# A hybrid decoder layer on eight cores: the next chunk's input prepared inside the selected branch and transposed by DMA, weights kept as bf16, and their loads spread over three queues

**Trace summary.** The page is one execution under the profiler, slowest core; times in us unless marked ns, Lnnn a source line. Parts: engine busy times, 40 slices in busy tenths (PEclk is TensorE's granted clock), DMA queues, the critical chain, the costliest instruction groups (busy, mean ns, idle before and its releaser), DMA issues.

```text
span 3167.0 us, 48144 instructions; the slowest of 8 cores (3129.8 to 3167.0 us)
## 1 busy us (share of the span) xinstructions
PE 2461.3 (78%) x17968; PEld 1317.3 (42%) x18304; DVE 1538.7 (49%) x3592; ACT 1526.1 (48%) x3115; POOL 502.0 (16%) x1063
## 2 busy tenths in 40 slices
PE   0766889488966799677996679966699677898687
PEld 0443445244533355334553345533455344554333
DVE  3475663657344752547425483254732457421542
ACT  0253355234642366335763257732577525787321
POOL 2112201210022100211002110021100220101221
PEclk9878999798988899788997889988899788999899
DMA  9736656765567455573555725567145571455576
GB/s 186 132 59 119 116 92 109 162 110 99 103 151 128 76 87 101 145 136 61 93 94 146 135 55 92 89 155 140 41 81 88 136 133 20 87 88 82 125 127 126
DMA packets 120105, 340.88 MB, mean 108 GB/s; under 512 B 32192, under 2 KB 38976, under 8 KB 119744
## 3 DMA queue, kind: packets, MB, share of 16 engines
q0 software_dynamic: 74464, 264.20, 49.4%
q1 hardware_dynamic: 45408, 73.58, 7.6%
HBM read 577.78 MB, written 16.78 MB: 188 GB/s over the span
## 4 chain that ended last, share of the span: by engine, by line
PE 61%; DVE 19%; DMA 7%; issue 5%; ACT 4%; POOL 3%; SPq 0%; DVEq 0%; ACTq 0%
PE psb L143 35%; PE pss L143 15%; PE pso L143 9%; DMA WA<-wa 5%; DVE TH L123 3%; DVE H L115 2%; ACT junk L151 2%; POOL RS L115 2%; DMA KC<-KS 1%; PE psb L147 1%; DVE OXA L119 1%; DVE YATT L115 1%; DVE UTBF L115 1%; POOL WB L103 1%; DVE part L115 1%
## 5 line engine op out<-in xcount | busy, mean ns | idle before, releaser
L151 ACT ACTIVATE P<-pss 128x512 bf16<-128x512 f32 (+1 forms) x1728 | 896.4, 529 | 432.2 <-PE pss L143 401.3
L143 PE MATMUL psb<-UTBF,WB 128*128 128x512 bf16 (+1 forms) x3264 | 907.2, 382 | 15.4 <-DVE UTBF L115 6.6
L103 POOL DMA_DIRECT2D WB<-wb x368 | 199.7, 545 | 1535.7 <-PE psb L143 1518.9
L143 PE MATMUL pss<-QS,KE 128*128 128x512 bf16 (+3 forms) x1085 | 392.3, 362 | 19.0 <-ACT P L151 18.1
L143 PEld LDWEIGHTS psb<-UTBF,WB 128*128 128x128 bf16 x3392 | 296.6, 99 | 224.4 <-issue 11.6
L143 PE MATMUL psb<-WB,AT 128*128 128x512 bf16 x1363 | 379.3, 382 | 6.7 <-DVE UTBF L111 3.2
L143 PEld LDWEIGHTS pso<-VV,P 128*128 128x128 bf16 x4224 | 274.5, 98 | 239.4 <-issue 5.9
L143 PE MATMUL pso<-VV,P 128*128 128x65 bf16 x4224 | 314.9, 194 | 4.1 <-ACT P L151 3.1
L123 DVE SCALAR_TENSOR_TENSOR TH<-TH,psb 128x512 f32<-128x512 f32 x176 | 120.8, 686 | 341.3 <-ACT TH L151 341.2
L151 ACT ACTIVATE junk<-psb 128x512 bf16<-128x512 f32 x192 | 114.4, 596 | 254.1 <-PE psb L143 251.6
L123 DVE SCALAR_TENSOR_TENSOR TH<-psb,RS,gpost_s 128x512 f32<-128x512 f32 x160 | 119.5, 747 | 182.1 <-POOL RS L115 174.6
(11 more groups left out here) (173 smaller groups left out, 3226.2 us busy)
## 6 DMA issues: line engine op xcount, KB each, us to landing
WB<-wb POOLq DMA_DIRECT2D x368, 512.0 KB, 5.7
WA<-wa POOLq DMA_DIRECT2D x124, 512.0 KB, 7.0
XT<-x SPq DMA_DIRECT2D x32, 512.0 KB, 6.7
H<-x SPq DMA_DIRECT2D x32, 512.0 KB, 5.8
out<-H SPq DMA_DIRECT2D x32, 512.0 KB, 4.1
gpost_s<-gpost SPq DMA_DIRECT2D x24, 512.0 KB, 9.5
WB<-wm POOLq DMA_DIRECT2D x8, 512.0 KB, 24.9
QS<-RO SPq DMA_DIRECT2D x128, 32.0 KB, 7.0
```

What stands on the lines that cost most here:

```text
L103: return self.carry(self.eng.dma_start(**k))
L143: return self.carry(self.eng.matmul(*a, **k))
L151: return self.carry(self.eng.activation(**k))
```

**Old kernel.**

- time, median of 3 runs: 3180.65 us
- profiled execution: 3168.09 us, span 3167.0 us (cores 3129.8 to 3167.0)
- granted TensorE clock, mean: 0.902
- PE busy: 2461.3 us (78%), 17968 matmuls
- DVE busy: 1538.7 us (49%)
- ACT busy: 1526.1 us (48%)
- POOL busy: 502.0 us (16%)
- DMA queue of GpSimd: 264.20 MB, 49.4% of 16 engines' span
- hardware DMA queue: 73.58 MB, 7.6%
- HBM read: 577.78 MB

**Task.**

```python
u = rmsnorm(h, norm_mix_pre)
proj = u @ w_in       # conv gates and input (3 x 512), q (512), k/v cmp, slc, win (6 x 128), branch gates (24)
y_conv = short_conv_mixer(bg, cg, xin, conv_w)              # gated, 3 taps
y_att = nsa_mixer(...)   # per block of 128 queries, 8 heads of 64 in 2 groups, three branches:
    # cmp: k and v of 32 tokens (stride 16) through w1, silu, w2; softmax; importance of 64-token blocks
    # slc: the 16 best of 64 blocks by importance; softmax over their tokens
    # win: softmax over the last 512 tokens
    # o = gate0 * o_cmp + gate1 * o_slc + gate2 * o_win
mixed = concat([rmsnorm(y_conv, norm_conv_out), rmsnorm(y_att, norm_attn_out)])
h = h + rmsnorm(mixed @ w_out, norm_mix_post)
hn = rmsnorm(h, norm_x_pre)                                  # cross attention, 4 heads, 256 memory tokens
h = h + rmsnorm(cross_attention(hn @ w_q_x, rmsnorm(mem, norm_mem) @ w_kv_x) @ w_o_x, norm_x_post)
hn = rmsnorm(h, norm_ffn_pre)
g, up = split(hn @ w_gate_up)                                # width 2816
h = h + rmsnorm((silu(g) * up) @ w_down, norm_ffn_post)
```

**Patch.**

- The norm stages are split: "sq" (square and sum on ScalarE, root on GpSimd), "unit" (scaling on VectorE), "turn" (transposition) and "gain".
- For chunk c+1 these stages stand among the scores and values of chunk c's selected branch. The transposition of this input is a DMA issued by SyncE from UA to UT, and the gain is applied in place by eight VectorE operations.
- The first load of each weight is converted by GpSimd as before; SyncE then stores the bf16 tile to HBM. Later loads read that copy: WB's are issued by SyncE, WA's by ScalarE.
- The bias stages of the compression weights ("hb") stand beside the first use of the same weights and share their loads; wide constants, the first WB loads and the residual's loads are issued later in the first chunk; the projections of k_cmp and v_cmp come first in a chunk.
- The selection ("pick", "bias") works on four tiles of 128 queries at once; filler weights ("rest", which no engine acts on) are added behind heads; the posts of an output projection and of the last norm have stages of their own, and squares and posts stand among the matmuls.

```diff
@@ -199,58 +204,66 @@
         out.append((w, stage))
 
     if c == 0:
-        add(2.5, "unit", "a", 0, 0)
-        add(2.5, "unit", "a", 0, 1)
-        for kv in range(2):
-            for hc in range(2):
-                add(1.0, "hb", kv, hc)
-    add(0.5, "angles", c)
-    add(1.0, "turn", "a", c, 0)
-    add(1.0, "unit", "a", c, 2)
-    add(1.0, "turn", "a", c, 1)
-    add(1.0, "unit", "a", c, 3)
-    add(1.5, "turn", "a", c, 2)
-    add(2.5, "turn", "a", c, 3)
-    for blk in ("k1", "k2", "kc", "vc", "qa1", "qa2"):
+        for tt in range(4):
+            add(1.0, "sq", "a", 0, tt)
+            add(0.5, "unit", "a", 0, tt)
+            add(0.5, "turn", "a", 0, tt)
+            add(0.5, "gain", "a", 0, tt)
+    add(0.2, "angles", c)
+    for blk in ("kc", "vc"):
         add(8 * MM_US, "proj", c, blk)
-        if blk in ("k2", "qa2"):
-            add(0.0, "rope", c, ("k2", "qa2").index(blk))
+    for tt in range(4):
+        add(1.1, "vg", c, tt)
+    for blk in ("k1", "k2"):
+        add(8 * MM_US, "proj", c, blk)
+    add(0.0, "rope", c, 0)
     for hc in range(2):
+        if c == 0:
+            add(0.5, "hb", 0, hc)
         add(0.8, "hid", c, 0, hc)
+    for blk in ("qa1", "qa2"):
+        add(8 * MM_US, "proj", c, blk)
+    add(0.0, "rope", c, 1)
+    for hc in range(2):
+        if c == 0:
+            add(0.5, "hb", 1, hc)
+        add(0.8, "hid", c, 1, hc)
 ...
-    between = [(4 + i, (0.2, ("pick", c, 0, i))) for i in range(4)]
+    between = [(7, (0.8, ("pick", c, 0)))]
     out.extend(branch("cmp", c, between))
-    between = [(4, (0.2, ("bias", c, 0, tt))) for tt in range(4)]
-    between += [(4 + i, (0.2, ("pick", c, 1, i))) for i in range(4)]
-    between += [(1, (0.2, ("bias", c, 1, tt))) for tt in range(4)]
+    between = [(4, (1.5, ("bias", c, 0))), (5, (0.8, ("pick", c, 1))), (0, (1.5, ("bias", c, 1)))]
     out.extend(branch("win", c, between))
-    out.extend(branch("slc", c))
-    add(1.5, "unit", "ya", c, 0)
-    add(1.5, "unit", "ya", c, 1)
-    add(0.5, "turn", "ya", c, 0)
-    add(1.0, "unit", "ya", c, 2)
-    add(0.5, "turn", "ya", c, 1)
-    add(1.0, "unit", "ya", c, 3)
-    add(0.5, "turn", "ya", c, 2)
+    slc = branch("slc", c)
+    ahead = []
     if c + 1 < n:
-        add(0.5, "unit", "a", c + 1, 0)
-    add(0.5, "turn", "ya", c, 3)
-    if c + 1 < n:
-        add(0.5, "unit", "a", c + 1, 1)
+        for tt in range(4):
+            at = 0.3 + 0.15 * tt
+            ahead += [(at, (0.8, ("sq", "a", c + 1, tt))), (at + 0.05, (0.5, ("unit", "a", c + 1, tt))),
+                      (at + 0.09, (0.45, ("turn", "a", c + 1, tt))), (at + 0.12, (0.5, ("gain", "a", c + 1, tt)))]
+    for i, stage in enumerate(slc):
+        while ahead and ahead[0][0] * len(slc) <= i:
+            out.append(ahead.pop(0)[1])
+        out.append(stage)
+    for tt in range(4):
+        add(0.6, "sq", "ya", c, tt)
+        if tt > 0:
+            add(0.4, "unit", "ya", c, tt - 1)
+        if tt > 1:
+            add(0.3, "turn", "ya", c, tt - 2)
+            add(0.3, "gain", "ya", c, tt - 2)
+    add(0.6, "unit", "ya", c, 3)
+    add(0.6, "turn", "ya", c, 2)
+    add(0.3, "gain", "ya", c, 2)
+    add(0.6, "turn", "ya", c, 3)
+    add(0.3, "gain", "ya", c, 3)
 ...
+                if tt > 0 and (hf, q) == (1, 0):
+                    add(0.0, "post", i, c, tt - 1)
+                if tt > 1 and (hf, q) == (0, 1):
+                    add(0.0, "sq", kind, c, tt - 2)
+                if tt > 1 and (hf, q) == (1, 1):
+                    add(0.0, "unit", kind, c, tt - 2)
+    add(1.0, "sq", kind, c, 2)
+    add(1.0, "turn", kind, c, 0)
+    add(0.5, "post", i, c, 3)
+    add(0.5, "gain", kind, c, 0)
+    add(1.5, "unit", kind, c, 2)
+    add(1.0, "sq", kind, c, 3)
+    add(1.0, "turn", kind, c, 1)
+    add(0.5, "gain", kind, c, 1)
+    add(1.5, "unit", kind, c, 3)
+    add(1.0, "turn", kind, c, 2)
+    add(0.5, "gain", kind, c, 2)
+    add(1.0, "turn", kind, c, 3)
+    add(2.0, "gain", kind, c, 3)
 ...
+    keep_d = dict(wa=nc.dram_tensor("keep_a", [N_A, 128, 2048], BF16).ap(), wb=nc.dram_tensor("keep_b", [N_B, 128, 2048], BF16).ap())
 ...
+    slot_next = {}
     for use, n in slot_end.items():
-        slot_ends.setdefault(n, []).append(use)
+        name, i = slot_at[use]
+        if i + ahead[name] < len(slot_order[name]):
+            slot_next.setdefault(n, []).append(slot_order[name][i + ahead[name]])
+    kept = set()
+    first_loads = [use for name in "AB" for use in slot_order[name] if not (slot_source(name, use) in kept or kept.add(slot_source(name, use)))]
+    first_load = set(first_loads)
 ...
+        def pe_bias(c, g):
+            pt = pe_bank(O, "sel", c, g)[:, :].bitcast(BF16)
+            pe.wait_ge(*ev.at("picked", c, g, 3))
+            for tt in range(4):
+                ins = pe.transpose(pt[:, tt * 128:(tt + 1) * 128], nbq[:, tt, :], ident[:])
+            ins.then_inc(*ev.up("pe_turn", "turned", "sel", c, g))
 ...
+        def act_load(q, use):
+            name, i = slot_at[use]
+            array, row = slot_source(name, use)
+            q.wait_ge(*ev.at("kept", array, row))
+            w_ready(q, use)
+            q.dma_start(out=w_of(*use)[:, :], in_=keep_d[array][row]).then_inc(*ev.up("kept_w%s_slot%d" % (name, i % ahead[name]), "w", *use, by=16))
 ...
+            for n, (stage, *a) in enumerate(order):
+                for use in slot_next.get(n - 2, ()):
+                    if use not in first_load and slot_at[use][0] == "A":
+                        act_load(act, use)
 ...
+        def w_ready(eng, use):
+
+            name, i = slot_at[use]
+            if i >= ahead[name]:
+                before = slot_order[name][i - ahead[name]]
+                eng.wait_ge(*ev.at("w_used", *before))
+                if before in first_load and slot_source(name, before)[0] != "wm":
+                    eng.wait_ge(*ev.at("kept", *slot_source(name, before)))
+
+        def pool_load(use):
+
+            name, i = slot_at[use]
             array, row = slot_source(name, use)
-            pool.dma_start(out=buf[:, :], in_=w_d[array][row]).then_inc(*ev.up("w%s_slot%d" % (name, n % len(W[name].bufs)), "w", *use, by=16))
+            w_ready(pool, use)
 ...
+            for use in slot_order["A"][:NA]:
+                pool_load(use)
             pool.memset(POWER[:], -0.5).then_inc(*ev.up("pool_mean", "power"))
             pool.wait_ge(*ev.at("power"))
-            for dst, src in ((KE[0][64:128, :], ewide_d), (KE[1][0:64, :], ewide_d), (tri[:], tri_d), (cmpb[:], cmpb_d), (VCMP[:].rearrange("p j g e -> p (j g e)"), vinit_d),
-                             (WG[:], krows(wg_d)), (W2K[:], krows(w2k_d)), (W2V[:], krows(w2v_d))):
+            for dst, src in ((WG[:], krows(wg_d)), (W2K[:], krows(w2k_d)), (W2V[:], krows(w2v_d)), (tri[:], tri_d), (cmpb[:], cmpb_d),
+                             (VCMP[:].rearrange("p j g e -> p (j g e)"), vinit_d)):
                 pool.dma_start(out=dst, in_=src).then_inc(*ev.up("cast_more", "cast_more", by=16))
             for n, (stage, *a) in enumerate(order):
-                for use in slot_ends.get(n, ()):
-                    pool_load("A" if use in slot_order["A"] else "B")
-                if stage == "unit":
+                for use in slot_next.get(n, ()):
+                    if use in first_load:
+                        pool_load(use)
+                if stage == "rope" and a == [0, 1]:
+                    for use in slot_order["B"][:NB]:
+                        pool_load(use)
+                if stage == "csum" and a[0] == 0:
+                    for dst in (KE[0][64:128, :], KE[1][0:64, :]):
+                        pool.dma_start(out=dst, in_=ewide_d).then_inc(*ev.up("cast_wide", "cast_wide", by=16))
 ...
+        def sp_turn(kind, c, tt):
+            sp.wait_ge(*ev.at("unit", kind, c, tt))
+            if c > 0 and tt == 0:
+                sp.wait_ge(*ev.at("mm", "conv", c - 1, 3, 2))
+            sp.dma_start_transpose(out=UT[:, :, tt * 128:(tt + 1) * 128], in_=UA.of(kind, c, tt)[:, :]).then_inc(*ev.up("ut_tile%d" % tt, "turned", kind, c, tt, by=16))
+
+        def sp_keep(use):
+            name, i = slot_at[use]
+            array, row = slot_source(name, use)
+            sp.wait_ge(*ev.at("w", *use))
+            sp.dma_start(out=keep_d[array][row], in_=w_of(*use)[:, :]).then_inc(*ev.up("kept_%s%d" % (name, i % ahead[name]), "kept", array, row, by=16))
 ...
+            stored_uses = set()
+            for n, (stage, *a) in enumerate(order):
+                for use in slot_next.get(n, ()):
+                    if use not in first_load and slot_at[use][0] == "B":
+                        act_load(sp, use)
+                for name, use in slots_of((stage, *a)):
+                    if use in first_load and use not in stored_uses and slot_source(name, use)[0] != "wm":
+                        stored_uses.add(use)
+                        sp_keep(use)
+                if stage == "csum" and a[0] == 0:
+                    sp_gpost(0, 0)
```

(105 more changed lines are left out.)

75 lines of the change are left out of this document (19 added, 56 removed).

**Outcome.** New time over old: 0.958, so faster.

| | before | changed |
|---|---|---|
| time, median | 3187.64 us (4 runs, 3178.78 to 3238.28) | 3050.73 us (4 runs, 3043.04 to 3059.09) |
| ratio, 95% interval | | 0.958 (0.9534 to 0.9626) |
| span profiled | 3167.0 us | 3052.0 us |
| first output projection starts | 247.2 us | 279.3 us |
| from there to that of the eighth chunk | 2687.3 us | 2538.7 us |

The account below looks back on a forecast made before the run. TensorE was taken to bound the kernel, busy 2,461 of 3,167 us. Terms of 210, 70, 40 and 30 us sum to 350 us, less about 100 us back, giving 2,930 us, range 2,820 to 3,080 us.

Parts of the forecast that it names:

- The seams: Between chunks: preparing the next input inside the selected branch, transposed by DMA, takes 30 us off the path at seven seams, 210 us.
- such waits: Waits behind the removed ones (yatt turns, cosine tables, the selection's result) becoming the last wait; part of about 100 us back.
- The 706 us: TensorE's time not busy with matmuls, of 3,167 us: waits said to gather at the opening and the seams between chunks.
- Transposing by DMA: At the fourth chunk's seam TensorE's transposes of the next input take 4.1 us; DMA takes them off the path.
- The opening: Start of the kernel: compression bias stages, large constants and dense weights move behind the first projections, about 40 us off.
- Copies and queues: Weight loads: separate queues and bf16 sources give 10 us at each of seven seams, 70 us; storing copies lengthens the first chunk.
- The named wait, on WA: TensorE's wait once per chunk, 16.6 us, for a weight of the attention ring.
- The spreading of squares and posts: Dense stages: spreading squares, gains and posts takes about a third of TensorE's 85.4 us of waits for UB, 30 us.
- The slow side: DMA transposes delay dense weights: 32 stopping TensorE 12 us each end near 3,260 us; chance 0.05 for slower by over 2%.

**Why the time fell inside the range and the reasons did not hold.**

The forecast was 2,930 us, a gain of 250; measured were 3,051 us and 4.2%, some 134 us, inside the range and about half of the forecast gain. The main cause of the measured 4.2% is two things of nearly equal size, and the preparation of the next input is neither. Against the kernel before, the re-cut stages alone (split norms and posts, the opening, the order of the projections, the selection by four tiles, TensorE's transposes at the seam, all weights from f32) measured 0.9748, about 80 us less. The bf16 copies with loads by SyncE and ScalarE on top measured 0.9487, another 83 us. Moving the preparation into the selected branch, with TensorE's transposes, then measured 0.9497: nothing. Transposing there by DMA, which is the changed kernel, measured 0.958: 26 us given back by the ratios, 36 by the times (3,014 to 3,051).

- **The seams were to give 210 us, because the waits for the next input and its transposes leave the path.** This step failed. The row was right, 25.8 us of waits at one seam, and those waits did go: in the kernel before with only this part changed, TensorE's waits for the normalised tiles fell from 188.1 to 65.4 us. But the time fell by 0.5%, 15 us. Behind them stood waits that had run in their shadow: for the rotation of the keys (19.9 to 88.2 us) and for the move of the compression keys (19.7 to 52.9 us). At the fourth seam, where the next input had been waited for 25.8 us, TensorE now waited 13.3 us for the rotation and 6.5 us for the move. I had named such waits and put 100 us on them for the whole change; on this part alone 102 us came up where 123 had gone. At the fourth seam of the changed kernel the last to end were the sine and cosine tables of the new chunk: VectorE's steps for them stand behind the last norm of the attention output and ran from 1307.1 to 1314.7 us, and TensorE stood 8.5 us until ScalarE had taken the cosine and emptied a PSUM tile. Another order of projections did not free them: with it added the kernel took 3,193 and 3,199 us, and with the old order put back the changed kernel took 3,047 and 3,057 us. With all else changed and TensorE transposing at the seam, it waited 77.2 us on the normalised tiles behind the opening and 33.4 on the tile that waits for the tables; in the changed kernel, with DMA transposes in the branch, these were 54.7 and 70.1. A kernel with the tables computed earlier was not run.
- **The 706 us in which TensorE is not busy were said to gather at the opening and the seams.** Only in part. Of the waits before, 248 us are on tiles that stages inside the chunks hand to each other: the normalised tokens of the dense side 85.4, the attention values' scratch tile `part` 82.7, the softmax's exponentials P 35.3, the cross attention's output OXA 28.4 and the dense side's scratch TH 16.5 us. And 706 is too large, as 336 matmuls are missing from that trace (17,968 against 18,304 weight loads); with all 18,304 the kernel with the preparation alone was busy for 2,508 us.
- **Transposing by DMA takes 4 us a chunk off TensorE.** It does, and costs more. With DMA transposes the first chunk's output projection started at 279.3 us, with TensorE's at the seam at 243.5. The transposes make nearly all of this and the place little, as with DMA transposes at the seam it started at 275.5. In the opening the four tiles go one by one, a transpose and its gains ahead of the next scaling, so that the first projection started at 56.7 us and not at 41.2; in the first chunk's short branch VectorE waited 25.5 us for four transposes, and the attention values with it. In later chunks the branch is long enough to hide them: VectorE waited another 103 us for them, but TensorE waited 3.9 us on `part` behind the first chunk, against 23.8 in it. At a seam they are not hidden: 31.5 us of waiting per seam when the preparation stood there with DMA transposes, and 3,154 and 3,156 us in all. That run alone suggests that the place is worth 100 us; the run with TensorE's transposes at the seam showed that the place only hides a cost that the change itself had brought. The rate of the transfer does not explain the loss. The Trainium skill, "Advanced Engine Details and Errata", section "X-Bar Transpose (TRN2)", says that transposing DMAs are as fast as regular ones. By the time to landing the trace does not contradict it: 256 KB transposed landed in 4.8 us (median of 32), and of plain loads issued by the same engine 256 KB, one row spread over 128 partitions, landed in 4.4 us (median of 8) and 512 KB in 3.5 (median of 322). But the tile is ready only 4.1 us or more after the issue, and the gain then takes 1.4 us of VectorE, where TensorE's eight transposes took 1.0 us and the gain on the way out of PSUM 1.2. "VectorE: DVE Perf Modes" of the Trainium skill, "Rules for kernel authors", advises TensorE for 128x128 when the result may go to PSUM; the runs agree (0.9497 against 0.958).
- **The opening was to give 40 us.** Its start did: with the stages alone the first projection began at 40.3 us where it had begun at 81.7. But the first output projection moved from 247.2 to 236.2 us only, 11 us. The work that starts earlier meets other loads. Before this output projection TensorE waited 22.5 us for weights, which come one by one through three tiles (13.9 us for one of them), and 11.3 us for the wide constants, which the change itself loads later. The copies then took 7 us of the 11 back, and the DMA transposes 36 more.
- **Copies and queues were to give 10 us at each seam, and to lengthen the first chunk.** On the re-cut stages this came near: 12.7 us in each of the seven stretches between output projections, 89 us together, and 7 us lost in the first chunk (236.2 to 243.5). The second stretch, where the dense weights are stored, lost none: 340 us with copies against 347 without. But the size hangs on the rest: taken away from the changed kernel, the copies were worth 59 to 67 us, and on the kernel before with the preparation 37 us, with 17 us lost in the first chunk. The named wait, on WA, fell by 34.7 us (90.9 to 56.2), half of the 70. The rest shows on the convolution's input XIN (27.6 to 4.1), the normalised tiles (130.6 to 113.0) and the wide constants (11.3 to 2.4). HBM reads fell from 573.58 to 349.71 MB, and a dense weight lands in 3.4 instead of 6.2 us. Halved reads and freed queues were always changed together, so which of them it is stays open.
- **The spreading of squares and posts was to give 30 us.** The named wait, for UB, fell as forecast, by 34 us (85.4 to 51.8). But the re-cut stages as a whole gave 80 us, and the largest fall was one that I had not priced, on `part`, the scratch tile through which VectorE empties the PSUM tiles of the attention values: 82.7 us before, and 8.5 us with the stages alone. Of the 82.7 us, 41.7 stood before TensorE's transposes of the selection masks and 41.0 before the values of the compressed and the window branch. That points at the selection by four tiles at once, but which of the re-cut stages frees it was not tried.
- **The slow side: transposes of tens of us, and dense weights late behind them.** The mechanism was there in small: 4.8 us to landing, 12.2 at most, and no wait of TensorE for a dense weight. The sum for it was wrong too: 32 times 12 us on top of 2,930 is 3,314 us, not 3,260.

So the time fell inside the range by offsetting errors, which is luck: the seams gave 15 us or nothing for 210, the DMA transposes cost 26 to 36 where they were to save, and the re-cut stages brought 80 us, more than the 70 of the opening and the spreading, with a fall on `part` that I had not forecast.

**What to carry to other kernels.**

When a stage is taken out of a seam, read what else becomes ready only there (here the sine and cosine tables and a move) and price the seam by the last of them; removing the first in a queue of waits may bring a tenth of its length (here 15 of 123 us). Judge a new placing apart from a new mechanism: a stage that has been made slower looks as if its placing were worth much. Weights that are read in every chunk were worth a bf16 copy in HBM here, though the first pass has to store it: 37 to 83 us, by what else bounded the kernel.

**What the runs showed of the hardware.**

A DMA transpose of 128x1024 bf16 held SyncE's queue for 1.2 us (median, 4.9 at most) and landed after 4.1 to 12.2 us; 32 of them raised the packets of that queue from 100,560 to 134,352, about 1,056 each:

```profile
L107 SPq DMA_TRANSPOSE UT<-UA x32: 1222/1262/4912, 26.9 to 2386.4; - x32
...
DMA to landing us min/median/max: 4.1/4.8/12.2
```

Plain transfers of the same run, issued by SyncE too, were about as long under way: 256 KB of positions, one row spread over 128 partitions, 3.3 to 8.9 us (median 4.4), and 32 KB from one SBUF tile to another 2.7 to 16.0 us (median 5.6).

TensorE's granted clock, which lies between its levels of 1.2 and 2.4 GHz as a mean, was higher in the kernels in which TensorE waited less: 0.902 before, 0.911 and 0.909 (medians of the two dies) with the stages alone, 0.919 with the copies too. From the sixth to the seventh output projection, 418.8 us before and 385.1 us with stages and copies, it was 0.91 and 0.94. I had not counted this. What share of the gain is the clock's was not separated.
